# A spatial gating stage: Gelu in place in a ring of seven, value scalings spread, last values turned inside a chunk

**Profiler page.** The page is one execution under the profiler, slowest core; times in us unless marked ns, Lnnn a source line. Parts: engine busy times, 40 slices in busy tenths (PEclk is TensorE's granted clock), DMA queues, the critical chain, the costliest instruction groups (busy, mean ns, idle before and its releaser), DMA issues. The chain is left out here.

```text
span 498.2 us, 7888 instructions; the slowest of 8 cores (495.1 to 498.2 us)
## 1 busy us (share of the span) xinstructions
PE 462.9 (93%) x2796; PEld 393.5 (79%) x2796; DVE 393.9 (79%) x639; ACT 319.9 (64%) x555; POOL 200.8 (40%) x215
## 2 busy tenths in 40 slices
PE   2999999799999999999999999999559899999995
PEld 1899999799999999999999999976256455545552
DVE  3776668577567899999999966688786887888993
ACT  4555567576445688777877644548544787777861
POOL 6534400353232124656555631233100147777770
PEclk9999999899999999999999999999757999999998
DMA  7999997545398888676666685776024699999990
GB/s 193 277 316 307 205 267 232 153 129 170 103 322 251 251 271 250 223 218 213 212 214 209 187 278 187 236 260 187 17 84 133 206 321 330 328 342 311 330 315 26
DMA packets 35467, 112.89 MB, mean 227 GB/s; under 512 B 3609, under 2 KB 9161, under 8 KB 35427
## 3 DMA queue, kind: packets, MB, share of 16 engines
q1 hardware_dynamic: 33072, 110.30, 69.6%
q10 hardware_dynamic: 2227, 2.03, 2.4%
q0 software_dynamic: 128, 0.05, 0.1%
HBM read 110.92 MB, written 1.45 MB: 226 GB/s over the span
## 5 line engine op out<-in xcount | busy, mean ns | idle before, releaser
L828 DVE TENSOR_TENSOR w_l<-raw_a,w_h 128x1024 fp32r<-128x1024 f32 x129 | 158.7, 1247 | 28.3 <-ACT w_h L575 27.5
L1233 PE MATMUL ps<-hn_s,w_h 128*128 128x392 f32 x480 | 143.9, 369 | 0.4
L575 ACT ACTIVATE w_h<-raw_a 128x1024 fp32r<-128x1024 f32 x129 | 132.7, 1048 | 16.9 <-DMA raw_a<-stream 11.8
L1234 PE MATMUL ps<-hn_s,w_l 128*128 128x196 f32 x480 | 121.8, 254 | 0.0
L1234 PEld LDWEIGHTS ps<-hn_s,w_l 128*128 128x128 f32 x480 | 92.5, 193 | 0.0
L1233 PEld LDWEIGHTS ps<-hn_s,w_h 128*128 128x128 f32 x480 | 90.9, 189 | 1.7 <-issue 1.4
L1233 PE MATMUL ps<-act_s,w_h 128*128 128x392 f32 x304 | 89.2, 365 | 1.0 <-DVE w_l L828 0.6
L828 DVE TENSOR_TENSOR w_l<-raw_b,w_h 128x1024 fp32r<-128x1024 f32 x60 | 73.1, 1242 | 13.7 <-ACT w_h L575 13.7
L1234 PE MATMUL ps<-act_s,w_l 128*128 128x196 f32 x304 | 76.7, 252 | 0.0
L575 ACT ACTIVATE w_h<-raw_b 128x1024 fp32r<-128x1024 f32 x60 | 61.2, 1047 | 5.0 <-PE ps L1304 3.0
L511 POOL TENSOR_TENSOR ff_p<-ff_c 128x196 f32<-128x196 f32 x22 | 37.5, 1702 | 56.4 <-ACT ff_c L673 56.4
(11 more groups left out here) (182 smaller groups left out, 797.6 us busy)
## 6 DMA issues: line engine op xcount, KB each, us to landing
raw_a<-stream SPq DMA_DIRECT2D x136, 512.0 KB, 6.3
raw_b<-stream SPq DMA_DIRECT2D x64, 512.0 KB, 6.4
mix_w<-ws_t SPq DMA_DIRECT2D x4, 528.0 KB, 8.9
mix_b<-b_s SPq DMA_DIRECT2D x4, 392.0 KB, 9.7
rel_lines<-line_sb ACTq DMA_DIRECT2D x1, 1138.5 KB, 14.4
h<-x_t SPq DMA_DIRECT2D x8, 130.0 KB, 7.2
bias<-rel_lines ACTq DMA_DIRECT2D x1, 845.2 KB
out<-h SPq DMA_DIRECT2D x2, 138.0 KB
```

The costliest lines, as they stand in the source:

```text
L575: act.activation(halves(c)[0], raw(c), ACT.Copy).then_inc(hi_split, 1)
L828: dve.tensor_tensor(halves(c)[1], raw(c), halves(c)[0].bitcast(F32), ALU.subtract)\
L1233: pe.matmul(both, stat_h, mov, start=start, stop=False)
L1234: return pe.matmul(both[:, 0], stat_l, mov_h, start=False, stop=stop)
```

**Old kernel.**

- median of 3 runs: 499.79 us (499.1 to 500.79)
- profiled execution, its own time: 499.95 us
- its span (slowest core; cores 495.1 to 498.2): 498.2 us
- PE, PEld busy: 462.9 us (93%), 393.5 us (79%)
- DVE, ACT, POOL busy: 393.9 us (79%), 319.9 us (64%), 200.8 us (40%)
- mean granted TensorE clock, core 0: 0.969
- the 16 gate chunks, core 0: about 70 to 128 us of the span

**Reference program.**

```python
def sgu_mixer(h, w_in, v_gain, w_s, b_s, w_out):
    z = jax.nn.gelu(h @ w_in, approximate=False)
    u, v = jnp.split(z, 2, axis=-1)
    v = rms_norm(v, v_gain).reshape(B, nc, CHUNK, SGU_GROUPS, SGU_GROUP_DIM)
    w_causal = jnp.tril(w_s)
    s = jnp.einsum('gts,bcsgd->bctgd', w_causal, v) + b_s.T[:, :, None]
    return (u * s.reshape(B, S, SGU_WIDTH)) @ w_out
```

**Change tried.** The buffer `sg_a` goes; the add, the row scaling and the Gelu all work in place in `sg_u`, which has seven buffers in place of four, and VectorE's add (from the eighth chunk on) waits for gating, where before ScalarE's Gelu did (from the fifth on). The twelve root scalings stand one per chunk, in chunks 1 to 12, right behind the `sg_t` copy and ahead of the split and the Gelu; before, three stood in chunk 2 and the others behind the Gelu. The last value group is turned after four of the eight k-steps of the first gate chunk, ScalarE squares the last four groups before its first `sg_t` copy, VectorE computes their mean before its first add, and the three copies to `v_all` stand one each in chunks 1 to 3, where before all three stood in chunk 0. The mixes stand at other chunks (`MIX_TURNS`).

```diff
--- before.py
+++ after.py
@@ -79,8 +79,8 @@
 WS_PARTS = ((0, 0, WS_0), (1, LEAD, WS_1), (2, WIN - 4, WS_2))
 LATE = 4
 MIX_AFTER = (8, 11, 14, 17)
-MIX_TURNS = [[], [], [], [], [0], [1, 2], [3, 4], [5, 6], [7, 8]] + [[g] for g in range(9, GROUPS)]
-ROOT_TURNS = {2: (0, 1, 2), 3: (3,), 4: (4,), 5: (5,), 6: (6,), 7: (7, 8), 9: (9,), 10: (10,), 11: (11,)}
+U_RING = 7
+MIX_TURNS = [[], [], [], [], [0], [1], [2, 3], [4, 5], [6], [7], [8, 9], [10], [11], [12, 13], [14], [15]]
 MIX_BANKS = (4, 5, 6)
 OUT_BANKS, DN_BANKS = (1, 6, 7), (6, 7, 4)
 PAIR_BANKS = (2, 4, 0)
@@ -185,8 +185,7 @@
         mix_w = sb("mix_w", [P, GROUPS, WS_WIDE], F32, gate_mem)
         mix_b = sb("mix_b", [P, GROUPS, WIN], F32, gate_mem)
         causal = sb("causal", [P, WS_COLS], F32, gate_mem)
-        sg_a = sb("sg_a", [P, 2, WIN], F32, gate_mem)
-        sg_u = sb("sg_u", [P, 4, WIN], F32, gate_mem)
+        sg_u = sb("sg_u", [P, U_RING, WIN], F32, gate_mem)
         sg_t = sb("sg_t", [P, 2, WIN], F32, gate_mem)
         sg_s = sb("sg_s", [P, 3, WIN], F32, gate_mem)
         rel_sb = sb("rel_sb", [BUCKETS, HEADS], F32, gate_mem)
@@ -481,7 +480,7 @@
 
                 pool.wait_ge(mix_added, g + 1)
                 pool.wait_ge(u_gelu, g + 1)
-                pool.tensor_tensor(sg_s[:, g % 3, :], sg_s[:, g % 3, :], sg_u[:, g % 4, :], ALU.mult)\
+                pool.tensor_tensor(sg_s[:, g % 3, :], sg_s[:, g % 3, :], sg_u[:, g % U_RING, :], ALU.mult)\
                     .then_inc(gated, 1)
 
             def gate_lo(g):
@@ -630,21 +629,19 @@
 
             def gelu(g):
                 act.wait_ge(u_scaled, g + 1)
-                if g >= 4:
-                    act.wait_ge(gated, g - 3)
-                act.activation(sg_u[:, g % 4, :], sg_a[:, g % 2, :], ACT.Gelu).then_inc(u_gelu, 1)
-
+                u = sg_u[:, g % U_RING, :]
+                act.activation(u, u, ACT.Gelu).then_inc(u_gelu, 1)
+
+            square_values(GROUPS // 4 - 1)
             for g in range(GROUPS):
                 act.wait_ge(chunk_used, C_U + g + 1)
                 if g >= 2:
                     act.wait_ge(main_free, G_U + g - 1)
                 act.activation(sg_t[:, g % 2, :], ps[:, (g + 1) % 4, WIN:2 * WIN], ACT.Copy).then_inc(u_copied, 1)
-                if g == 0:
-                    square_values(GROUPS // 4 - 1)
+                if 1 <= g <= 12:
+                    root_values(g - 1)
                 advance(C_U + g + 2)
                 gelu(g)
-                for n in ROOT_TURNS.get(g, ()):
-                    root_values(n)
                 if g >= 1:
                     for i in MIX_TURNS[g - 1]:
                         gate_hi(i)
@@ -899,8 +896,8 @@
             dve.scalar_tensor_tensor(out=qk_gain[:], in0=gain(PC_QK), scalar=HD ** -0.5, in1=gain(PC_QK + 1),
                                      op0=ALU.mult, op1=ALU.mult).then_inc(gains_ready, 1)
 
-            def place_values(j):
-                for t in range(3):
+            def place_values(j, tiles=range(3)):
+                for t in tiles:
                     dve.wait_ge(v_squared, 3 * j + t + 1)
                     part = slice(j * 512, (j + 1) * 512)
                     dve.tensor_copy(v_all[:, t, part], ps[:, TURNED_BANKS[j % 2][t], :]).then_inc(v_placed, 1)
@@ -921,7 +918,6 @@
                 dve.wait_ge(v_sum, 1)
                 dve.tensor_scalar(v_mean[:, 1, 0:3], v_mean[:, 0, 0:3], 1.0 / (GROUPS * P), EPS, ALU.mult, ALU.add)\
                     .then_inc(vmean_ready, 1)
-                place_values(GROUPS // 4 - 1)
 
 
             def mix(g):
@@ -934,17 +930,18 @@
                                          scalar=gain(PC_VG + g), in1=mix_b[:, g, :], op0=ALU.mult, op1=ALU.add)\
                     .then_inc(mix_added, 1)
 
+            values_root()
             for g in range(GROUPS):
                 dve.wait_ge(u_copied, g + 1)
-                if g >= 2:
-                    dve.wait_ge(u_gelu, g - 1)
-                dve.tensor_tensor(sg_a[:, g % 2, :], ps[:, (g + 1) % 4, 0:WIN], sg_t[:, g % 2, :], ALU.add)\
-                    .then_inc(main_free, 1)
+                if g >= U_RING:
+                    dve.wait_ge(gated, g - U_RING + 1)
+                u = sg_u[:, g % U_RING, :]
+                dve.tensor_tensor(u, ps[:, (g + 1) % 4, 0:WIN], sg_t[:, g % 2, :], ALU.add).then_inc(main_free, 1)
                 dve.wait_ge(main_free, G_U + g + 1)
-                dve.tensor_tensor(sg_a[:, g % 2, :], sg_a[:, g % 2, :], r_row[:, win], ALU.mult).then_inc(u_scaled, 1)
-                if g == 0:
-                    values_root()
+                dve.tensor_tensor(u, u, r_row[:, win], ALU.mult).then_inc(u_scaled, 1)
                 advance(C_U + g + 2)
+                if 1 <= g <= 3:
+                    place_values(GROUPS // 4 - 1, (g - 1,))
                 for i in MIX_TURNS[g]:
                     mix(i)
             advance(C_OUT + 2)
@@ -1248,15 +1245,16 @@
                 pe.wait_ge(diag_ready, parts)
                 pe.matmul(ps[:, SUMS, 0:w], ones[:], diag[:, 0:w], start=True, stop=True).then_inc(row_spread, 1)
 
-            def split_tile(c, n, first, dst):
+            def split_tile(c, n, first, dst, ks=range(KT)):
 
                 pe.wait_ge(lo_split, c + 1)
-                for k in range(KT):
+                for k in ks:
                     if first:
                         pe.wait_ge(hn_lo, KT * n + k + 1)
                     m = mm2(dst, w_h[:, c % RING, blk(k)], w_l[:, c % RING, blk(k)], hn_s[:, k, :, win],
                             hn_h[:, k, win], k == 0, k == KT - 1)
-                m.then_inc(chunk_used, 1)
+                if ks.stop == KT:
+                    m.then_inc(chunk_used, 1)
 
             def project(base, kt, banks, a_base, ready, chunks):
 
@@ -1370,9 +1368,12 @@
                     pe.wait_ge(v_placed, 9)
                 else:
                     pe.wait_ge(main_free, G_U + g - 3)
-                split_tile(C_U + g, 0, False, ps[:, (g + 1) % 4, 0:2 * WIN])
                 if g == 0:
+                    split_tile(C_U, 0, False, ps[:, 1, 0:2 * WIN], range(KT // 2))
                     turn_values(GROUPS - 1)
+                    split_tile(C_U, 0, False, ps[:, 1, 0:2 * WIN], range(KT // 2, KT))
+                else:
+                    split_tile(C_U + g, 0, False, ps[:, (g + 1) % 4, 0:2 * WIN])
                 if g == 4:
                     pe.wait_ge(v_placed, 12)
                 for i in MIX_TURNS[g]:
```

**After the run.** The edit saved 0.67% of the run time.

| | before | after |
|---|---|---|
| median of 6 runs each, in turns on one chip | 500.13 us (498.73 to 500.79) | 496.81 us (495.29 to 497.32) |
| ratio of the runs, 95% interval | | 0.9933 (0.9921 to 0.9944) |
| span of the slowest core in the profiled execution | 498.2 us | 493.6 us |
| PE / DVE / ACT busy | 462.9 / 393.9 / 319.9 us | 460.7 / 393.4 / 319.8 us |
| TensorE from the first gate chunk's start to its last mix, mean of 8 cores | 55.3 us | 52.2 us |

The change made the kernel 3.3 us (0.67%) faster, and the stage that it touches is 3.1 us shorter; the rest moved by 0.5 us. The last two lines of the table are read from the start times of each core's matmuls (of the first 128x196 matmul with `w_l`, and of the last mix).

What follows compares the result with a forecast made beforehand. TensorE was taken to set the pace, losing time only where it waits. 3.1 - 1.3 = 1.8 us, plus 1.7 us of clock, gave 499.8 - 3.5 = 496.3 us; predicted 496.4 us, range 494.2 to 499.2.

Steps and rivals of the forecast that it cites:

- The 3.1 us wait goes, by the ring: Around the first gate chunks: seven buffers end the Gelu's 4.7 us wait for gating, and TensorE's 3.1 us wait goes.
- The scaling for the fifth mix comes a chunk earlier: ScalarE's root scaling that TensorE's fifth mix needs was said to come one chunk earlier, helping end the 3.1 us wait.
- A new wait ahead of the first mix, 2.0 us in place of 0.7: TensorE, ahead of its first mix, waits for VectorE's third copy: 2.0 us in place of 0.7 us.
- The estimate's turn of VectorE: VectorE's add, scaling and split (1.9 us) plus one copy (0.63 us): some 2.6 us per chunk with small waits.
- The early squaring lets VectorE start about 2 us sooner: Before the first mix: earlier squaring starts VectorE about 2 us sooner, already included in the 2.0 us wait estimate.
- The clock stays up behind the shorter wait, 1.7 us: TensorE avoids half clock behind the shorter wait, a further gain of 1.7 us, held likelier than not.
- No later wait: Later in the stage TensorE had no wait, and none should arise: mixes are spread and the ring is loose.
- The sum: Total gain: 3.1 - 1.3 = 1.8 us of waiting, plus 1.7 us of clock, 3.5 us off 499.8 us.
- The strongest way to no gain: New wait over 3 us takes the clock down: 499.8 us, or 501 if a mix waits too; same 0.17, slower 0.04.

**Why the prediction was right, and where its sizes were off.**

The main cause of the 3.3 us: with four buffers for the Gelu's results, ScalarE stood at the Gelu until GpSimd had gated an earlier chunk, 4.7 us in two waits, and the root scaling that TensorE's fifth mix needs stood behind it in ScalarE's order; TensorE waited 3.1 us. Seven buffers take that away, and TensorE's idle time in the gating stage falls from 3.84 to 1.67 us. With the ring as the only change the kernel took 495.2 us beside 499.4, and TensorE kept just 0.7 us of waiting. With everything but the ring it took 497.8 us: the later places of scalings and mixes also leave only 0.4 to 0.7 us of waiting there, so the whole change has more than one remedy for the same wait. The copies that VectorE now makes one per chunk give 1.7 us of waiting back.

Step by step:

- *The 3.1 us wait goes, by the ring.* Right, on all eight cores: the ring alone removes it, and moving the mixes alone does not (499.8 us; 2.2 us of waiting stand ahead of the next mix). In the kernel before the scaling ran at 93.06 us, right behind a Gelu that was held 2.36 us, though the root that it multiplies by had been ready since 76.0 us (GpSimd made it from 75.16 us on, in 0.86 us). The Trainium skill, page "TensorE: Matmul & The Clock Gate", section "Architectural detail: the array is 16× 32×32, not 1× 128×128", says that ScalarE and VectorE take their instructions strictly in order; the trace agrees, with an idle ScalarE and a ready scaling behind the held Gelu.
- *The scaling for the fifth mix comes a chunk earlier.* Wrong: by the diff it stands a chunk later, in the seventh gate chunk ahead of the Gelu, where it stood in the sixth behind the Gelu. This did no harm, as its mix moved a chunk later too.
- *A new wait ahead of the first mix, 2.0 us in place of 0.7.* Right in kind, 0.3 us too large: it is 1.7 us, and its cause is the copies spread over three chunks. Put together again in the first chunk they leave no wait at all, and the kernel took 493.5 us, 5.9 us below its kernel before. The estimate's turn of VectorE was 2.6 us and measured 2.4: it added up the durations of add, scaling and split (1.9 us), but their records overlap, and in the kernel before one add already followed the other by 1.8 us (77.92 and 79.72 us).
- *The early squaring lets VectorE start about 2 us sooner.* Mis-sized. VectorE's second turn did begin 2.05 us sooner (5.95 us behind the start of the gate chunks, against 8.00), but with the turning put back late it began at 6.88 us and the wait grew by 0.7 us only. So 0.9 us of the 2.05 are the early turning's; the rest comes with the copies no longer in the first chunk, and those came back as the wait.
- *The clock stays up behind the shorter wait, 1.7 us.* Half right. It was priced as one event for the kernel, and it is one for each core: behind the same 1.7 us wait three cores of eight fell to 1.2 GHz and five did not, against six of eight before. Beside a stage at full clock the mean stage lost 1.4 us to the clock before and 0.6 us after, so the term is 0.8 us.
- *No later wait.* Right: TensorE has none between the first mix and the last.

The sum was 1.8 + 1.7 = 3.5 us. What came is 2.3 us of stage at full clock (53.85 to 51.55, for 3.84 to 1.67 us of waiting) and 0.8 us of clock, 3.1 us of stage, and 3.3 us in the time. So the nearness of 496.4 to the measured 496.8 us is in part luck: 0.5 us too little for the waits and 0.9 us too much for the clock partly cancelled, with 0.2 us of difference between stage and time and 0.3 us of baseline beside them. The strongest way to no gain, a new wait of over 3 us, did not come, but it was nearer than it looked: at 2.4 us of wait, with the turning late, seven cores fell to half clock and 1.5 us of gain were left.

What the prediction did not ask is which parts are needed. The ring alone was 4.2 us below its kernel before, the whole change with its copies together 5.9 us, the whole change as it is 3.3 us: the other parts add to the ring, and the spread copies cost more than they add.

**What to carry to other kernels.**

When an engine in the middle waits for a free buffer, look at what stands behind that instruction in its program: here 4.7 us at a Gelu cost TensorE 3.1 us through a scaling whose data were ready and which stood behind it. Work that several later steps wait for as a whole (all twelve copies before the first mix) belongs at the front, where 1.88 us delayed nothing; evenly spread, its last piece came 1.7 us late. A wait of TensorE is to be priced with the clock behind it, core by core, and the time of the slowest core hides how many cores paid.

**What the runs showed of the hardware.**

The cores of one execution differ in whether TensorE's clock falls behind the same idle time. With no wait, or one of 0.7 us, no core of eight fell. With 1.7 us three did in the kernel after and five in that without the ring; with 2.2 us (and 0.7 us three and fourteen microseconds ahead of it) four; with 2.4 us seven; with 3.1 us (and 0.7 us eleven microseconds ahead of it) six. A fall costs 1.6 us of stage on most cores, about 3.4 us at 1.2 GHz in place of 2.4. It costs 2.6 us on two cores of the kernel before and 2.7 us on two of the kernel with the mixes' table alone; those four are the cores on which the fall came while TensorE still waited (on core 2 of the kernel before at 92.4 us, with the mix at 93.72), and their half clock lasted twice as long. In these stretches the granted clock has two levels, with values between them only where a stretch holds both. The Trainium skill, page "TensorE: Matmul & The Clock Gate", section "Part 1: The HAM clock gate (the "warmup" mystery)", says that half speed is the default and that activity releases the full one; the rows agree, as the matmuls at 0.50 came behind idle time and full speed came back while TensorE was busy. One and the same program, with the same wait of 1.67 us on every core, falls on some cores and not on others; what sets it for a core was not tried.

An idle time of TensorE costs about 0.2 us more than the profile gives for it. At full clock the stage is 0.95 us longer than that without a wait for 0.74 us of idle time, 1.91 us longer for 1.67, 2.60 us for 2.37, and 4.21 us for two waits of 3.84 together. TensorE's records of the kernel after, core 0, show most of it, at the mix behind the wait and at the next one, which has none:

```profile
82.15 0.94 PE L1358 MATMUL ps<-mix_w,v_all 128*128 128x196 f32 x6 [1.67 <-DVE v_all L903]
82.95 0.42 PE L1230 MATMUL ps<-hn_s,w_h 128*128 128x392 f32 x1
...
86.85 0.26 PE L1231 MATMUL ps<-hn_s,w_l 128*128 128x196 f32 x1
86.94 0.86 PE L1358 MATMUL ps<-mix_w,v_all 128*128 128x196 f32 x6
87.66 0.42 PE L1230 MATMUL ps<-hn_s,w_h 128*128 128x392 f32 x1
```

Back to back, the mix starts 0.09 us behind the start of a matmul whose record lasts 0.26 us, so the two overlap by 0.17 us, and an idle time that is counted from the end of a record leaves this out. Behind the wait the six matmuls of the mix take 0.80 us from their start to the next matmul's, without a wait 0.72 us.
